# Stick-breaking attention on eight cores: running products multiplied with steps between neighbouring values

### Which function is being tuned?

```python
def block(args):
    q_blk, blk = args
    z = jnp.einsum('bhqd,bhkd->bhqk', q_blk, kf) * scale
    q_pos = blk * SB_BLOCK + jnp.arange(SB_BLOCK)
    before = key_pos[None, :] < q_pos[:, None]
    u = jnp.where(before, jax.nn.log_sigmoid(-z), 0.0)
    rem = lax.cumsum(u, axis=3, reverse=True) - u
    a = jnp.where(before, jnp.exp(jax.nn.log_sigmoid(z) + rem), 0.0)
    return jnp.einsum('bhqk,bhkd->bhqd', a, vf)
```

### What does the change do?

The second sigmoid, the multiplication into weights and the tiles of weights are gone. The running products themselves are transposed, copied and multiplied with steps v(k-1) - v(k), which GpSimd makes in place of a block's values. The shifted values come by two more loads for each block, into a ring of two; GpSimd makes the steps of block n+1 after the carry of the first unit of block n (those of blocks 0 and 1 ahead of everything). A matmul of one row, with ones, begins each sum with the newest value. A load of block n waits until the steps of block n-2 are made. `local` takes tiles of the values as its own, where it had tiles for itself.

```diff
@@ StickInputs
+        self.before = [sb(f"before{b}", [P, KEY_TILES, W_VS]) for b in range(2)]
+        self.newest = sb("newest", [1, OWN, W_VS])
...
-        queue.dma_start(self.values[b][:], self.A["tok"][:, block * KEY_TILES:(block + 1) * KEY_TILES, VS_AT:]).then_inc(self.kv_in[b], 16)
+        first, tok, before = block * KEY_TILES, self.A["tok"], self.before[n % 2]
+        queue.dma_start(self.values[b][:], tok[:, first:first + KEY_TILES, VS_AT:]).then_inc(self.kv_in[b], 16)
+        queue.dma_start(before[1:P, :, :], tok[0:P - 1, first:first + KEY_TILES, VS_AT:]).then_inc(self.kv_in[b], 16)
+        at = 0 if block else 1
+        queue.dma_start(before[0:1, at:, :], tok[P - 1:P, first + at - 1:first + KEY_TILES - 1, VS_AT:]).then_inc(self.kv_in[b], 16)
...
@@ stick
-    Z_RING, G_RING, A_RING, T_RING = 2, 2, 3, 3
+    Z_RING, G_RING, L_RING, T_RING = 2, 2, 3, 3
+    LOADS = 5 * 16
...
                 for n in range(2, KEY_BLOCKS):
+                    sp.wait_ge(steps_done, n - 1)
                     if n >= KEY_RING:
...
                         nc.scalar.activation(stay[u % G_RING][:, :, 0:W], z_ps[:, u % Z_RING], ACT.Sigmoid, scale=-1.0).then_inc(stay_done, 1)
-                        if u >= A_RING:
-                            act.wait_ge(turned, u - A_RING + 1)
-                        nc.scalar.activation(a[u % A_RING][:], z_ps[:, u % Z_RING], ACT.Sigmoid).then_inc(taken, 1)
...
-                        pe.wait_ge(kv_in[n % KEY_RING], 48 * (n // KEY_RING + 1))
+                        pe.wait_ge(kv_in[n % KEY_RING], LOADS * (n // KEY_RING + 1))
                         if u >= Z_RING:
-                            pe.wait_ge(taken, u - Z_RING + 1)
+                            pe.wait_ge(stay_done, u - Z_RING + 1)
...
                 def turn(u):
-                    pe.wait_ge(weighed, u + 1)
+                    pe.wait_ge(scanned, HALVES * (u + 1))
...
                 def output(u):
                     n, m, j = units[u]
-                    pe.wait_ge(a_t_done, u + 1)
+                    if u == first_of(m, j):
+                        for r in range(HALVES):
+                            nc.tensor.matmul(out(r), newest[:, j, columns(r)], one[:], start=(n == 0), stop=True, skip_group_check=True)
+                    pe.wait_ge(steps_done, n + 1)
+                    pe.wait_ge(left_t_done, u + 1)
...
             @block.gpsimd
             def _(pool):
+                def value_steps(n):
+
+                    b = n % KEY_RING
+                    pool.wait_ge(kv_in[b], LOADS * (n // KEY_RING + 1))
+                    if n == KEY_BLOCKS - 1:
+                        nc.gpsimd.memset(before[n % 2][0:1, 0, :], 0.0).then_inc(first_zero, 1)
+                        pool.wait_ge(first_zero, 1)
+                    nc.gpsimd.tensor_tensor(values[b][:], before[n % 2][:], values[b][:], ALU.subtract).then_inc(steps_done, 1)
+                value_steps(0)
+                value_steps(1)
                 for u in range(UNITS):
...
+                    if n and u == units_through(n - 1) and n + 1 < KEY_BLOCKS:
+                        value_steps(n + 1)
...
-                    if u >= G_RING:
-                        dve.wait_ge(carried, u - G_RING + 1)
-                        dve.wait_ge(weighed, u - G_RING + 1)
+                    if u >= L_RING:
+                        dve.wait_ge(carried, u - L_RING + 1)
+                        dve.wait_ge(turned, u - L_RING + 1)
...
-                    dve.wait_ge(taken, u + 1)
-                    dve.wait_ge(scanned, HALVES * (u + 1))
-                    nc.vector.tensor_tensor(w[:], w[:], l[:, :, 1:], ALU.mult).then_inc(weighed, 1)
```

More of the change, by code:

```diff
@@ L866, in load_first @@
             queue.dma_start(dst[:], self.A[src]).then_inc(self.const_in, 16)
+        newest = self.A["tok"].rearrange("p (j c) w -> p j c w", c=SEG)[P - 1:P, :, SEG - 1, VS_AT:]
+        queue.dma_start(self.newest[:], newest).then_inc(self.const_in, 16)
         for n in range(2):
@@ L911, in stick @@
     before_it = lambda u: max(v for v in range(u) if units[v][1:] == units[u][1:])
-    Z_RING, G_RING, A_RING, T_RING = 2, 2, 3, 3
+    Z_RING, G_RING, L_RING, T_RING = 2, 2, 3, 3
+    LOADS = 5 * 16
     with ExitStack() as ctx:
         sb, ps, sem = allocator(nc, ctx, "s_")
-        keys, values, hidden, ident, const_in, kv_in = inputs.keys, inputs.values, inputs.hidden, inputs.ident, inputs.const_in, inputs.kv_in
+        keys, values, before, newest = inputs.keys, inputs.values, inputs.before, inputs.newest
+        hidden, ident, const_in, kv_in = inputs.hidden, inputs.ident, inputs.const_in, inputs.kv_in
         stay = [sb(f"stay{b}", [P, HALVES, W + 1]) for b in range(G_RING)]
[L917 to L920, removed]
+        left = [sb(f"left{b}", [P, HALVES, W + 1]) for b in range(L_RING)]
+        left_t = [sb(f"left_t{b}", [P, HALVES, KEY_TILES, P]) for b in range(T_RING)]
+        carry, zero, one = sb("carry", [P, PAIRS, OWN, HALVES]), sb("zero", [P, 1]), sb("one", [1, P])
         z_ps, t_ps, o_ps = ps("z_ps", [P, Z_RING, HALVES, W]), ps("t_ps", [P, HALVES, KEY_TILES, P]), ps("o_ps", [P, PAIRS, OWN_TOKENS])
-        z_done, stay_done, taken, set_up = (sem(n) for n in ("z_done", "stay_done", "taken", "set_up"))
-        scanned, weighed, carried, turned, a_t_done, out_done, y_done = (sem(n) for n in (
-            "scanned", "weighed", "carried", "turned", "a_t_done", "out_done", "y_done"))
+        z_done, stay_done, set_up, first_zero, steps_done = (sem(n) for n in ("z_done", "stay_done", "set_up", "first_zero", "steps_done"))
+        scanned, carried, turned, left_t_done, out_done, y_done = (sem(n) for n in (
+            "scanned", "carried", "turned", "left_t_done", "out_done", "y_done"))
         with nc.Block() as block:
@@ L960, in keep_turned @@
                         act.wait_ge(out_done, u - T_RING + 1)
-                    nc.scalar.activation(a_t[u % T_RING][:], t_ps[:], ACT.Copy).then_inc(a_t_done, 1)
+                    nc.scalar.activation(left_t[u % T_RING][:], t_ps[:], ACT.Copy).then_inc(left_t_done, 1)
                 take(0)
@@ L969, in _ @@
             def _(pe):
-                pe.wait_ge(const_in, 32)
+                pe.wait_ge(const_in, 48)
                 def scores(u):
@@ L990, in turn @@
                 def turn(u):
-                    pe.wait_ge(weighed, u + 1)
+                    pe.wait_ge(scanned, HALVES * (u + 1))
                     if u:
-                        pe.wait_ge(a_t_done, u)
+                        pe.wait_ge(left_t_done, u)
                     for r in range(HALVES):
                         for t in range(KEY_TILES):
-                            mm = nc.tensor.transpose(t_ps[:, r, t, :], a[u % A_RING][:, r, t * P:(t + 1) * P], ident[:])
+                            mm = nc.tensor.transpose(t_ps[:, r, t, :], left[u % L_RING][:, r, t * P:(t + 1) * P], ident[:])
                     mm.then_inc(turned, 1)
@@ L1000, in output @@
                     n, m, j = units[u]
-                    pe.wait_ge(a_t_done, u + 1)
+                    out = lambda r: o_ps[r * HEAD:(r + 1) * HEAD, m, j * P:(j + 1) * P]
+                    columns = lambda r: slice((2 * m + r) * HEAD, (2 * m + r + 1) * HEAD)
+                    if u == 0:
+                        pe.wait_ge(set_up, 1)
+                    if u == first_of(m, j):
[3 more added lines that the diff above has]
+                    pe.wait_ge(left_t_done, u + 1)
                     for t in range(KEY_TILES):
                         for r in range(HALVES):
-                            head = 2 * m + r
-                            mm = nc.tensor.matmul(o_ps[r * HEAD:(r + 1) * HEAD, m, j * P:(j + 1) * P], values[n % KEY_RING][:, t, head * HEAD:(head + 1) * HEAD],
-                                                  a_t[u % T_RING][:, r, t, :], start=(n == 0 and t == 0), stop=True, skip_group_check=True)
+                            mm = nc.tensor.matmul(out(r), values[n % KEY_RING][:, t, columns(r)], left_t[u % T_RING][:, r, t, :], start=False, stop=True, skip_group_check=True)
                     mm.then_inc(out_done, 1)
@@ L1018, in _ @@
             def _(pool):
+                def value_steps(n):
[7 more added lines that the diff above has]
+                value_steps(1)
                 for u in range(UNITS):
-                    _, m, j = units[u]
+                    n, m, j = units[u]
                     pool.wait_ge(scanned, HALVES * (u + 1))
-                    nc.gpsimd.tensor_copy(carry[:, m, j, :].unsqueeze(2), left[u % G_RING][:, :, 0:1]).then_inc(carried, 1)
+                    nc.gpsimd.tensor_copy(carry[:, m, j, :].unsqueeze(2), left[u % L_RING][:, :, 0:1]).then_inc(carried, 1)
+                    if n and u == units_through(n - 1) and n + 1 < KEY_BLOCKS:
+                        value_steps(n + 1)
             @block.vector
@@ L1027, in _ @@
                     nc.vector.memset(stay[b][:, :, W:], 1.0)
+                nc.vector.memset(one[:], 1.0)
```

(23 more changed lines are left out.)

### What does the profiler show before the change?

The page is one execution under the profiler, slowest core; times in us unless marked ns, Lnnn a source line. Parts: engine busy times, 40 slices in busy tenths (PEclk is TensorE's granted clock), DMA queues, the critical chain, the costliest instruction groups (busy, mean ns, idle before and its releaser), DMA issues. The chain is left out here.

```text
span 1004.3 us, 14982 instructions; the slowest of 8 cores (990.8 to 1004.3 us)
## 1 busy us (share of the span) xinstructions
PE 871.5 (87%) x6286; PEld 796.8 (79%) x6286; DVE 574.3 (57%) x752; ACT 400.6 (40%) x583; POOL 38.2 (4%) x80
## 2 busy tenths in 40 slices
PE   1878999999999999999989999965788888738856
PEld 0778999999999999999978888965666666637645
DVE  5466765556765555676335632044699999636231
ACT  3333434343443434343243353120477777624120
POOL 1000000000000000000000000005000000101000
PEclk9899999999999999999989899987799999869969
DMA  3522223223222242221333346048674450032421
GB/s 108 190 81 88 89 92 114 106 105 96 100 78 86 106 138 92 85 72 81 113 114 87 85 143 206 8 131 263 210 250 171 101 45 2 7 90 18 55 48 42
DMA packets 54532, 102.82 MB, mean 102 GB/s; under 512 B 9088, under 2 KB 36480, under 8 KB 51904
## 3 DMA queue, kind: packets, MB, share of 16 engines
q1 hardware_dynamic: 54464, 101.86, 33.4%
HBM read 69.27 MB, written 29.16 MB: 98 GB/s over the span
## 5 line engine op out<-in xcount | busy, mean ns | idle before, releaser
L347 PE MATMUL a_chan_ps<-a_h_hi,a_wc_hi 128*128 128x256 f32 x640 | 186.8, 292 | 11.1 <-DVE a_h_lo L141 8.5
L348 PE MATMUL a_chan_ps<-a_h_lo,a_wc_hi 128*128 128x256 f32 x640 | 182.7, 285 | 0.0
L349 PE MATMUL a_chan_ps<-a_h_hi,a_wc_lo 128*128 128x256 f32 x640 | 182.7, 285 | 0.0
L361 PE MATMUL a_tok_ps<-a_wt_hi,a_h_hi 128*128 128x264 f32 (+1 forms) x512 | 159.7, 312 | 8.8 <-DVE a_wt_lo L383 7.2
L363 PE MATMUL a_tok_ps<-a_wt_hi,a_h_lo 128*128 128x264 f32 (+1 forms) x512 | 158.9, 310 | 0.0
L362 PE MATMUL a_tok_ps<-a_wt_lo,a_h_hi 128*128 128x264 f32 (+1 forms) x512 | 158.9, 310 | 0.0
L347 PEld LDWEIGHTS a_chan_ps<-a_h_hi,a_wc_hi 128*128 128x128 f32 x640 | 124.5, 195 | 12.5 <-DVE a_h_lo L141 9.2
L348 PEld LDWEIGHTS a_chan_ps<-a_h_lo,a_wc_hi 128*128 128x128 f32 x640 | 124.4, 194 | 0.4
L349 PEld LDWEIGHTS a_chan_ps<-a_h_hi,a_wc_lo 128*128 128x128 f32 x640 | 124.3, 194 | 0.0
L361 PEld LDWEIGHTS a_tok_ps<-a_wt_hi,a_h_hi 128*128 128x128 f32 x512 | 97.0, 189 | 9.5 <-DVE a_wt_lo L383 7.7
L362 PEld LDWEIGHTS a_tok_ps<-a_wt_lo,a_h_hi 128*128 128x128 f32 x512 | 97.0, 189 | 0.0
(11 more groups left out here) (233 smaller groups left out, 1482.4 us busy)
## 6 DMA issues: line engine op xcount, KB each, us to landing
a_xt<-in_x_view SPq DMA_DIRECT2D x16, 1024.0 KB, 4.8
tok<-a_tok SPq DMA_DIRECT2D x16, 652.0 KB, 3.0
b_w_raw<-in_w_own SPq DMA_DIRECT2D x20, 512.0 KB, 3.5
i_k_space<-ks SPq DMA_DIRECT2D x16, 512.0 KB, 6.2
km<-a_km_tok SPq DMA_DIRECT2D x16, 384.0 KB, 2.7
r_v<-tok SPq DMA_DIRECT2D x3, 1552.0 KB, 16.3
r_km<-km SPq DMA_DIRECT2D x3, 1536.0 KB, 10.4
ks<-a_ks_hi SPq DMA_DIRECT2D x16, 256.0 KB, 2.6
```

Source lines behind the costliest of these rows:

```text
L347: nc.tensor.matmul(out, wc_hi[:, i, k, :], hi[:, k, :], start=(k == 0), stop=False)
L348: nc.tensor.matmul(out, wc_hi[:, i, k, :], lo[:, k, :], start=False, stop=False)
L349: mm = nc.tensor.matmul(out, wc_lo[:, i, k, :], hi[:, k, :], start=False, stop=(k == KC - 1))
L361: nc.tensor.matmul(out, hi[:, k, t], wt_hi[half][:, k, :], start=(k == 0), stop=False)
```

### What were the times without the change?

| | before |
|---|---|
| time, median of 3 runs | 1012.7 us (1009.3 to 1079.45) |
| the profiled execution, its own time | 1006.13 us |
| span of the slowest core in it | 1004.3 us |
| TensorE busy over the span | 871.5 us (87%) |
| VectorE busy | 574.3 us (57%) |
| ScalarE busy | 400.6 us (40%) |
| GpSimd busy | 38.2 us (4%) |
| between 762 and 860 us of the span: VectorE busy | 95.0 of 98 us |
| in the same stretch: TensorE busy, ScalarE busy | 81.8 us, 75.5 us |

### Faster or slower?

Slower: a run takes 10.7% more time than it did.

The changed kernel takes 1118.03 us (median of 8 runs, 1116.43 to 1119.63), the kernel before 1010.8 us in the same set of runs; the ratio is 1.107 (95% interval 1.104 to 1.110). It is 10.7% slower, where a gain of about 2.5% was forecast. In a few executions of the kernels one die ran at a lower clock than the other; no ratio here counts them (the median of 1010.8 us does, without them it is 1009.7 us), and the one trace with such a die is read on the other die.

The account below looks back on a forecast made before the run. VectorE was taken to bound the stick-breaking stage at 3.70 us a unit, 2.85 us after the change. Saving 34 us, less 3 (diagonal units, one-row matmuls), 7 (block 4) and 1 (later start), about 23 us, gave 987 us, range 975 to 1002.

Parts of the forecast that it names:

- the price of the added loads: Start of the stick-breaking stage: the larger first loads may start it 1 us later.
- The shorter unit: Stick-breaking stage: without the multiplication on VectorE a unit takes 2.85 us in place of 3.70 us.
- The 34 us taken for 40 units: Stick-breaking stage: saving claimed from 40 units at 2.85 us each, 34 us.
- a loop over two units: Stick-breaking stage: product freeing the transposes to sigmoid two units on, with the next scans 5.6 us, 2.8 a unit.
- TensorE's own work: Stick-breaking stage: TensorE's 3.70 us a unit less 0.70 us idle, 3.0 us, a little less by weight loads.
- The wait for block 4: Stick-breaking stage: block 4's loads queue behind the output weights, GpSimd holds back carries, VectorE stops; 6 to 8 us.
- GpSimd's passes: Stick-breaking stage: GpSimd's steps of a block take about 2.6 us and fit beside one unit.
- the strongest case to the other side: Stick-breaking stage: GpSimd's waits repeat every block and its passes slow the scans; net cost 5 us, 1017 us.
- 34 less 3 and 7: Stick-breaking stage: 34 us saved, less about 3 for diagonal units and one-row matmuls, less 7 for block 4's wait.
- the stage behind unchanged: Stage after the stick-breaking stage: it shifts with that stage, its length unchanged.

### Why was the prediction wrong?

**The main cause.** The step that failed is the price of the added loads, the second copy of the values shifted by one row. The prediction put it at "1 us later" for the start of the stage and at nothing for SyncE's queue afterwards, as if these bytes moved like any others. They didn't: the transfer of 127 partitions moved at 24 GB/s with a DMA share of 0.07, about one engine in 16, and held SyncE 20 to 24 us, and every later load stood behind it. In the changed kernel the stick-breaking stage so began at 753.3 us in place of 714.1 us and lasted 229.5 us in place of 156.8 us, and the kernel took 1118.0 us where 987 us were forecast. Two runs show it from both sides. With nothing altered in the changed kernel but the cut, 127 rows as 112 and 15, it took 989.4 us beside 1004.8 us for the kernel before, and its stage began at 711.1 us in the median of the cores, as in the kernel before. And the kernel before, with its own load of values cut into 127 rows and 1, took 1097.5 us in the one run made of it. How the rate goes with the count was shown by a third cut: 124 rows moved at 96 GB/s, and the kernel with 124 and 3 rows took 1015.7 us. One, four and sixteen are the largest numbers up to 16 that divide 127, 124 and 112; the two rates read where nothing else was in flight, 24 and 96 GB/s, stand as one to four. The Trainium skill, "DMA: Bandwidth & Descriptors", section "Why a DMA increments its semaphore by 16 and not by 1", states this rule (the largest count of engines up to 16 that divides the slowest dimension; 127 partitions go to one engine), and the traces agree, with 24 and 96 GB/s. An estimate from its example could have been made before the run: 127 rows get 1/16 of the bandwidth of 128. The traces have 24 GB/s beside bursts of up to 385 GB/s, which is 1/16.

**The shorter unit.** The prediction took VectorE's multiplication for the limit and expected 2.85 us a unit without it. This step held in its reason and was a little too large in its size. Where a block was at hand the changed kernel made a unit in 2.94 to 2.96 us, against 3.70 us. The 34 us taken for 40 units were thus 30 us, a term about 4 us too large; a period of 2.96 us lies between the two bounds that the prediction read from the trace, 2.8 us for a loop over two units and 3.0 us for TensorE's own work.

**The wait for block 4.** The prediction had a new wait of 6 to 8 us for the fifth block of keys, number 4, whose loads stand behind those of the output weights. With the load cut into 112 and 15 rows the size held: VectorE stood 7.6 us before that block's first unit (5.5 to 8.7 us on the eight cores).

```profile
767.45 1.22 PE L992 MATMUL s_z_ps<-i_k_space,k_qs_hi 64*128 64x512 f32 x4 [6.41 <-DMA i_before<-tok]
...
770.20 2.46 DVE L1069 TENSOR_TENSOR_SCAN s_left<-s_stay,s_carry,s_zero 128x513 f32<-128x513 f32 x2 [7.63 <-ACT s_stay L963]
```

The times and the path were partly others than forecast. GpSimd began to wait at 753.5 us (742 us forecast) and the block was there at 767.5 us (756 us forecast), so the two errors cancel in the difference. And TensorE's scores were released by the same landing as GpSimd's pass, so that the wait came to VectorE through the scores at least as soon as through the carries that GpSimd held back. In the changed kernel the wait was lost among six of GpSimd, of up to 33.5 us. There the carries did stop VectorE as well: three of its waits, 28.5 us together, fall where the carry it needs stands behind a wait of GpSimd.

**GpSimd's passes.** They were said to fit beside one unit, and their length held (2.39 us, about 2.6 us forecast). That they hold up a scan was named only in the strongest case to the other side. It happens: a scan of 1.26 us takes up to 3.33 us when it meets a pass. On the slowest core of the run with 112 and 15 rows six of 80 scans were long, together by 9.9 us, and each of the six ran beside a pass. In the timelines of GpSimd and VectorE there:

```profile
794.36 2.37 POOL L1040 TENSOR_TENSOR i_values<-i_before,i_values 128x1024 f32<-128x1024 f32 x1
794.63 6.73 DVE L1069 TENSOR_TENSOR_SCAN s_left<-s_stay,s_carry,s_zero 128x513 f32<-128x513 f32 x4 [0.47 <-ACT s_stay L963]
```

Four scans take 6.73 us here, where four take 4.92 us elsewhere (2.46 us for two). With the passes cut to 2 elements the longest scan was 1.29 us and the stage about 5 us shorter (141.2 against 146.4 us, four cores of one trace each). The Trainium skill, "SBUF — State Buffer", section "SBUF: two separate sides", says that VectorE and GpSimd lock a port pair for a whole instruction when VectorE has two inputs in SBUF and GpSimd reads SBUF; the 2 us by which a scan grows beside a pass of 2.4 us agree. In the changed kernel only one scan was long, of 3.30 us, since VectorE mostly stood idle when a pass ran.

**The sum without the slow transfer.** The stage was to be 24 us shorter (34 less 3 and 7); with the load cut into 112 and 15 rows it was 10 us shorter (147.0 against 157.0 us, medians of the cores). Of the gap of 14 us, the unit's period explains 4 us and the scans held up about 5 us; about 5 us remain. Part of them lies in the first units: the sixth began 21.8 us after the stage's first scores, against 22.4 us before (medians of the cores), where five periods of 2.96 us in place of 3.70 us would have given 3.7 us. On the slowest core of that run TensorE was busy all of 730 to 740 us at a granted clock of 0.76, after 0.55 in the ten us before; whether the clock or the first passes set these units was not separated.

The prediction also had the stage behind unchanged. With 112 and 15 rows it was 11 us shorter (119.7 against 130.8 us, medians), although the change doesn't touch its arithmetic, and so the kernel gained 15 us where the stick-breaking stage gained 10 us. In the changed kernel it was not shorter (130.2 us). In the run with 124 and 3 rows two cores with the same code took 119.7 and 133.7 us for it, and the transfer that TensorE waits for first there landed after 14.7 us on one and 22.9 us on the other. What sets that stays open. The kernel's 989.4 us beside a forecast of 987 us are thus in part luck: too large a gain in the one stage and an unforeseen one in the other nearly cancel. The forecast's base isn't stated either: 987 us are 23 us below 1010 us, while 23 us below the median of 1012.7 us then on record would be 990 us.

**The lower clock.** The mean granted clock fell from 0.947 to 0.893 on the slowest core. It goes with the idle time: in the changed kernel's empty stretch from 735 to 752 us, in which TensorE does nothing, it is 0.50, the 1.2 GHz level, and the mean is back at 0.95 with the load cut into 112 and 15 rows. TensorE's whole busy time rose by 16 us only, 4 us of it for the new matmuls of one row, so the clock can't account for the 113 us by which the span grew.

**The chances.** A slower kernel was given 0.03, and the range ended at 1002 us. The forecast counted bytes and waits of the new loads, and not the shape of each transfer.

### What carries over to other kernels?

Look at the outermost count of every transfer (here its rows, the partitions), not only at its bytes: a shift by one row turned 128 partitions into 127 and a load that issued in 2 us into one that held the queue for 22 us; cut as 112 and 15, the same bytes issued in 1.2 us. When a load is added to a queue that others share, ask what waits behind it, since here all later blocks and the start of the stage did. A pass given to GpSimd isn't free for VectorE merely because GpSimd has the time: here it stretched a scan of 1.26 us to 3.33 us.

### What did the runs show that was not expected?

- A transfer's rate was stepped with its rows: 127 at 24 GB/s, 124 at 96 GB/s, 128 in bursts of 300 to 385 GB/s. Had one row off cost 1/128, the kernel before with its load cut would have stayed near 1005 us; it took 1097.5 us.
- The time of the slow transfer stands on SyncE's queue, as an entry of 20 to 24 us of the small transfer behind it (1 row, 4 KB). Whoever reads that row alone would blame the small one.
- A load of 776 KB at the head of the last stage landed after 14.7 us on one core and 22.9 us on another, with the same code in one execution (the run with 124 and 3 rows), and that stage took 119.7 and 133.7 us there: a difference larger than most terms of the sum. Its cause is open.
